# Splitting the last three contraction tiles of the experts' down projection into two fp32r parts

### Which function is being tuned?

```python
def swiglu(x, w_g, w_u, w_d):
    return (jax.nn.silu(x @ w_g) * (x @ w_u)) @ w_d

def moe_swiglu(x, w_router, b_router, w_g, w_u, w_d):
    logits = (x @ w_router).astype(jnp.float32) + b_router.astype(jnp.float32)
    top_v, top_i = lax.top_k(logits, TOP_K)
    top_w = jax.nn.softmax(top_v, axis=-1)
    ...
    y = jnp.zeros_like(x)
    for e in range(N_EXPERTS):
        y = y + combine[..., e:e + 1] * swiglu(x, w_g[e], w_u[e], w_d[e])
    return y
```

### What was edited?

Pieces 13 and 16 are split like all the others. `hth` and `htl` grow from 8 to 11 feature tiles and `ht32` goes. The split buffers are counted by the piece's own number, each slot of `eraw` is now released by VectorE's subtraction, and the orders of ScalarE and VectorE at the end of a turn have the two extra splits in them.

```diff
-F_SPLIT = 8
-SPLIT = [p for p in range(NPC) if p not in (13, 16)]
-NSP = len(SPLIT)
...
-        hth = at("hth", [P, F_SPLIT, CAP], F32R)
-        htl = at("htl", [P, F_SPLIT, CAP], F32R)
-        ht32 = at("ht32", [P, FET - F_SPLIT, CAP], F32)
+        hth = at("hth", [P, FET, CAP], F32R)
+        htl = at("htl", [P, FET, CAP], F32R)
... slot_free (SyncE)
-                if last in SPLIT:
-                    sp.wait_ge(e_lo, j * NSP + (SPLIT.index(last) + 1))
-                else:
-                    sp.wait_ge(e_used, j * NPC + (last + 1))
+                sp.wait_ge(e_lo, j * NPC + (last + 1))
... order of ScalarE at the end of a turn
                 hidden_high(4, j)
                 e_split(14, j)
                 hidden_high(5, j)
+                e_split(15, j)
+                xg_high(j + 1)
+                e_split(16, j)
+                y_out(0, j)
                 e_split(0, j + 1)
-                xg_high(j + 1)
-                y_out(0, j)
                 e_split(1, j + 1)
+                y_out(1, j)
                 e_split(2, j + 1)
-                y_out(1, j)
... order of VectorE at the end of a turn
+                hidden_low(4, j)
                 e_low(14, j)
+                hidden_low(5, j)
+                e_low(15, j)
+                xg_low(j + 1)
+                e_low(16, j)
                 e_low(0, j + 1)
-                xg_low(j + 1)
                 e_low(1, j + 1)
                 e_low(2, j + 1)
... piece (TensorE): every piece takes the former branch of the split ones
-                    else:
-                        pe.wait_ge(in_e[p % ERING], landed(p, j))
-                        for kk in range(kn):
-                            k = k0 + kk
-                            ins = mm(out, ht32[:, k - F_SPLIT, :], cols(eraw, p % ERING, kk), start=(k == 0),
-                                     stop=(k == last - 1))
...
-                pe.wait_ge(ht_hi, j * N_BLK + 6)
+                pe.wait_ge(ht_lo, j * N_BLK + 6)
                 piece(13)
```

More of the change, by code:

```diff
@@ L680, in _, with e_split @@
                 nc.scalar.activation(xrh[:, tt, :], X[:, tt, :], ACT.Copy).then_inc(xr_hi, 1)
-            def e_split(o, j):
-                p = SPLIT[o]
+            def e_split(p, j):
                 act.wait_ge(in_e[p % ERING], landed(p, j))
-                if o >= ESPL:
-                    act.wait_ge(e_used, j * NPC + (SPLIT[o - ESPL] + 1))
+                if p >= ESPL:
+                    act.wait_ge(e_used, j * NPC + (p - ESPL + 1))
                 elif not isinstance(j, int):
-                    act.wait_ge(e_used, (j - 1) * NPC + (SPLIT[o - ESPL] + 1))
+                    act.wait_ge(e_used, (j - 1) * NPC + (max(q for q in range(NPC) if q % ESPL == p) + 1))
                 n = (2 * blk(PIECES[p][1]) if PIECES[p][0] == "gu" else 4) * PIECES[p][3] * P
-                nc.scalar.activation(ewhi[:, o % ESPL, 0:n], eraw[:, p % ERING, 0:n], ACT.Copy).then_inc(e_hi, 1)
+                nc.scalar.activation(ewhi[:, p % ESPL, 0:n], eraw[:, p % ERING, 0:n], ACT.Copy).then_inc(e_hi, 1)
             for o in range(ESPL):
@@ L722, in hidden_high @@
                 n = blk(b)
-                dst = hth[:, 2 * b:2 * b + n, :] if 2 * b < F_SPLIT else ht32[:, 2 * b - F_SPLIT:2 * b - F_SPLIT + n, :]
-                nc.scalar.activation(dst, bank[B_HT[b % 2]][:, 0:n * CAP].rearrange("p (a n) -> p a n", a=n),
+                nc.scalar.activation(hth[:, 2 * b:2 * b + n, :], bank[B_HT[b % 2]][:, 0:n * CAP].rearrange("p (a n) -> p a n", a=n),
                                      ACT.Copy).then_inc(ht_hi, 1)
@@ L994, in x_low, with e_low @@
                 V.tensor_tensor(xrl[:, tt, :], X[:, tt, :], xrh[:, tt, :], ALU.subtract).then_inc(xr_lo, 1)
-            def e_low(o, j):
-                p = SPLIT[o]
+            def e_low(p, j):
                 n = (2 * blk(PIECES[p][1]) if PIECES[p][0] == "gu" else 4) * PIECES[p][3] * P
-                dve.wait_ge(e_hi, j * NSP + (o + 1))
-                V.tensor_tensor(ewlo[:, o % ESPL, 0:n], eraw[:, p % ERING, 0:n], ewhi[:, o % ESPL, 0:n],
+                dve.wait_ge(e_hi, j * NPC + (p + 1))
+                V.tensor_tensor(ewlo[:, p % ESPL, 0:n], eraw[:, p % ERING, 0:n], ewhi[:, p % ESPL, 0:n],
                                 ALU.subtract).then_inc(e_lo, 1)
@@ L1089, in hidden_low @@
                 dve.wait_ge(ht_hi, j * N_BLK + (b + 1))
-                V.tensor_tensor(htl[:, 2 * b:2 * b + 2, :],
-                                bank[B_HT[b % 2]][:, 0:2 * CAP].rearrange("p (a n) -> p a n", a=2),
-                                hth[:, 2 * b:2 * b + 2, :], ALU.subtract).then_inc(ht_lo, 1)
+                n = blk(b)
+                V.tensor_tensor(htl[:, 2 * b:2 * b + n, :],
+                                bank[B_HT[b % 2]][:, 0:n * CAP].rearrange("p (a n) -> p a n", a=n),
+                                hth[:, 2 * b:2 * b + n, :], ALU.subtract).then_inc(ht_lo, 1)
             dve.wait_ge(rt_tab, 1)
@@ L1480, in hidden_features @@
                         pe.wait_ge(ht_hi, j * N_BLK + (b - 1))
-                        pe.wait_ge(ht_lo, j * (F_SPLIT // 2) + (b - 1))
+                        pe.wait_ge(ht_lo, j * N_BLK + (b - 1))
                     for i in range(blk(b)):
@@ L1495, in cols @@
                         return t[:, s, 0:n * kn * P].rearrange("p (c n) -> p c n", c=n)[:, :, kk * P:(kk + 1) * P]
[L1497 to L1500, removed]
-                        for kk in range(kn):
-                            k = k0 + kk
[L1503 to L1506, removed]
-                    else:
-                        pe.wait_ge(in_e[p % ERING], landed(p, j))
-                        for kk in range(kn):
-                            k = k0 + kk
-                            ins = mm(out, ht32[:, k - F_SPLIT, :], cols(eraw, p % ERING, kk), start=(k == 0),
-                                     stop=(k == last - 1))
+                    pe.wait_ge(e_lo, j * NPC + (p + 1))
+                    ah, al = (xgh, xgl) if what == "gu" else (hth, htl)
+                    for kk in range(kn):
+                        k = k0 + kk
+                        wh, wl = cols(ewhi, p % ESPL, kk), cols(ewlo, p % ESPL, kk)
+                        mm(out, ah[:, k, :], wh, start=(k == 0), stop=False)
+                        mm(out, ah[:, k, :], wl, start=False, stop=False)
+                        ins = mm(out, al[:, k, :], wh, start=False, stop=(k == last - 1))
                     ins.then_inc(e_used, 1)
@@ L1520, in _ @@
                         hidden_features(p // 2 - 1)
-                pe.wait_ge(ht_lo, j * (F_SPLIT // 2) + 2)
+                pe.wait_ge(ht_lo, j * N_BLK + 2)
                 pe.wait_ge(e_y, j * 2 + 1)
@@ L1524, in _ @@
                 hidden_features(5)
-                pe.wait_ge(ht_lo, j * (F_SPLIT // 2) + 4)
+                pe.wait_ge(ht_lo, j * N_BLK + 4)
                 piece(12)
                 rows_to_features()
-                pe.wait_ge(ht_hi, j * N_BLK + 6)
+                pe.wait_ge(ht_lo, j * N_BLK + 6)
                 piece(13)
```

### Where does the old version spend its time?

One profiled execution on the slowest core, in us unless ns is written; L12 is line 12 of the kernel. 1 busy time (PEld: TensorE's weight loads), 2 busy tenths in 40 slices (PEclk: granted clock), 3 DMA queues, 4 the chain that ended last, 5 costly groups with the idle time before them and its releaser, 6 DMA issues.

```text
span 1716.0 us, 19792 instructions
## 1 busy us (share of the span) xinstructions
PE 1601.0 (93%) x7239; PEld 1276.8 (74%) x7239; DVE 1162.0 (68%) x1304; ACT 775.3 (45%) x990; POOL 215.7 (13%) x130
## 2 busy tenths in 40 slices
PE   7999999959999999989999999799999999999990
PEld 6877778748888888767777787777777777777770
DVE  6888747574444423489786475687777788877786
ACT  5344442232222221253444422266666667666661
POOL 0400006040000000055000061330000000000006
PEclk9999999979999999999999999599999999999995
DMA  5222232224454232212222224569999999999994
GB/s 202 74 99 74 74 110 87 86 74 162 157 196 147 97 124 95 78 62 93 80 74 78 107 86 174 188 236 385 358 357 356 353 362 384 357 355 354 351 348 159
DMA packets 134380, 325.69 MB, mean 190 GB/s; under 512 B 7984, under 2 KB 19632, under 8 KB 133808
## 3 DMA queue, kind: packets, MB, share of 16 engines
q1 hardware_dynamic: 125584, 292.36, 48.0%
q0 software_dynamic: 5296, 19.92, 3.0%
q10 hardware_dynamic: 3440, 12.58, 1.8%
HBM read 300.20 MB, written 24.64 MB: 189 GB/s over the span
## 4 chain that ended last, share of the span: by engine, by line
PE 67%; DMA 13%; DVE 12%; ACT 4%; issue 4%; ACTq 0%; SPq 0%; POOL 0%; DVEq 0%
PE bank L1255 14%; PE bank L1256 13%; PE bank L1257 13%; DMA eraw<-expert_gu 12%; PE bank L1281 4%; PE bank L1282 4%; PE bank L1283 4%; PE bank L1504 3%; PE bank L1506 3%; PE bank L1505 3%; ACT ewhi L691 2%; PE bank L1511 2%; DVE ewlo L1001 2%; DVE xtl L798 1%; PE bank L1355 1%
## 5 line engine op out<-in xcount | busy, mean ns | idle before, releaser
L1001 DVE TENSOR_TENSOR ewlo<-eraw,ewhi 128x2048 fp32r<-128x2048 f32 x168 | 384.9, 2291 | 114.1 <-ACT ewhi L691 113.6
L1255 PE MATMUL bank<-xth,whi 128*128 128x512 f32 x928 | 375.4, 405 | 28.6 <-DVE xtl L798 26.1
L782 DVE TENSOR_TENSOR wlo<-raw,whi 128x1024 fp32r<-128x1024 f32 x170 | 231.3, 1365 | 216.7 <-ACT whi L502 216.4
L691 ACT ACTIVATE ewhi<-eraw 128x2048 fp32r<-128x2048 f32 x168 | 321.6, 1916 | 121.3 <-DMA eraw<-expert_gu 79.6
L1256 PE MATMUL bank<-xtl,whi 128*128 128x512 f32 x928 | 364.4, 393 | 0.0
L1257 PE MATMUL bank<-xth,wlo 128*128 128x512 f32 x928 | 364.1, 392 | 0.0
L502 ACT ACTIVATE whi<-raw 128x1024 fp32r<-128x1024 f32 x170 | 178.3, 1051 | 136.5 <-PE bank L1283 123.9
L1255 PEld LDWEIGHTS bank<-xth,whi 128*128 128x128 f32 x928 | 175.8, 189 | 80.5 <-issue 38.1
L1504 PE MATMUL bank<-ewhi,xgh 128*128 128x512 f32 (+1 forms) x528 | 205.5, 389 | 1.6 <-DVE xgl L1074 1.6
L1256 PEld LDWEIGHTS bank<-xtl,whi 128*128 128x128 f32 x928 | 176.0, 190 | 39.1 <-issue 3.8
L1257 PEld LDWEIGHTS bank<-xth,wlo 128*128 128x128 f32 x928 | 175.8, 189 | 37.9
(11 more groups left out here) (226 smaller groups left out, 2245.1 us busy)
## 6 DMA issues: line engine op xcount, KB each, us to landing
eraw<-expert_gu SPq DMA_DIRECT2D x124, 1024.0 KB, 9.1
raw<-dense_w SPq DMA_DIRECT2D x170, 512.0 KB, 3.4
eraw<-expert_dn SPq DMA_DIRECT2D x44, 1024.0 KB, 11.1
eraw<-expert_dn SPq DMA_DIRECT2D x22, 768.0 KB, 10.1
item_rows<-zero POOLq DMA_DIRECT2D x8, 1024.0 KB, 4.5
rows<-item_rows ACTq DMA_DIRECT2D x11, 512.0 KB, 6.7
item_results<-yrows ACTq DMA_DIRECT2D x11, 512.0 KB, 7.5
lngb<-lnrow SPq DMA_DIRECT2D x4, 1024.0 KB, 5.5
```

What stands on the lines that cost most here:

```text
L691: nc.scalar.activation(ewhi[:, o % ESPL, 0:n], eraw[:, p % ERING, 0:n], ACT.Copy).then_inc(e_hi, 1)
L782: V.tensor_tensor(wlo[:, g % SPL, :], raw[:, g % RAW, :], whi[:, g % SPL, :], ALU.subtract).then_inc(lo_done, 1)
L1001: V.tensor_tensor(ewlo[:, o % ESPL, 0:n], eraw[:, p % ERING, 0:n], ewhi[:, o % ESPL, 0:n], ALU.subtract).then_inc(e_lo, 1)
L1255: mm(out, wh, xh, start=first, stop=False)
```

### What were the times without the change?

| what | value |
|---|---|
| median of three runs | 1718.58 us |
| the profiled execution's own time | 1717.8 us |
| its span in the profile | 1716.0 us |
| TensorE matmul busy | 1601.0 us (93%) |
| VectorE busy | 1162.0 us (68%) |
| ScalarE busy | 775.3 us (45%) |
| moved by DMA, mean over the span | 325.69 MB, 190 GB/s |
| DMA rate in the slices of the expert loop | 348 to 385 GB/s |

### What was predicted before the run?

Transfers at 386 GB/s bound a turn at 47.5 us, TensorE and VectorE close; 48.5 us taken. Ten turn ends at 2.3 us give 23 us, the last turn 1 us: 1718.6 - 24 = 1694.6 us, range 1685 to 1709.

### Faster or slower?

Change in run time: +0.59%.

The changed kernel takes 1728.24 us (median of five runs, 1726.57 to 1729.88) where the kernel before takes 1718.58 us: a ratio of 1.0059, 95% interval 1.0044 to 1.0073, so about 10 us slower. The profiled execution took 1729.88 us, its span is 1728.0 us.

What follows compares the result with a forecast made beforehand.

Steps and rivals of the forecast that it cites:

- Plain pieces cost TensorE more than split ones: Expert loop, TensorE: a plain three-tile piece costs 2.59 us, its nine fp32r passes 2.07 us; 1.0 us a turn less.
- The hole in the loads: Around each turn's end transfers drop for 5.6 us, waiting for slot 1; earlier release should close it, 3.1 us a turn.
- VectorE's added work fits: Two 1536-column subtractions and two small ones, about 4.1 us on 40.8 busy of 50.8, mostly in down projection's gaps.
- "I take 48.5 us" for a turn: Expert-loop turn, 50.8 us before: at least 47.5 us by transfers, 48.5 us with part of the gap lost to short waits.
- The way to slower that was named: Expert loop: VectorE's idle waits stay, its 4.1 us add to each turn, TensorE's 1.0 us comes off: 1753 us; slower 0.05.

### Why was the prediction wrong?

The prediction was 1695 us, range 1685 to 1709, with 0.90 on faster; 1728.24 us was measured. The main cause is the wrap of the ring of three split buffers, its step from one turn of the expert loop to the next: with 17 split pieces in a turn instead of 15 the ring no longer closes, piece 0 of the next turn waits for the buffer of piece 15, and TensorE stands still for 2.29 us in each turn. With a fourth buffer and all else as changed the kernel took 1697.48 us, 30.8 us less.

- **Plain pieces cost TensorE more than split ones (2.59 against 2.07 us).** Right: TensorE's busy time fell by 5.9 us over the span, and by 14.6 us with the fourth buffer, although it runs 66 more matmuls.
- **The hole in the loads.** The prediction said that the slot held by the plain piece makes it and that an earlier release closes it, worth 3.1 us a turn. The release was right, and in these runs it closed the hole where the wrap's wait was away as well. In the changed kernel the load queue waits for VectorE's subtractions only, and ScalarE's waits for loads, 82.1 us in 450 us before, are gone; but a stretch of 4 us at 148 GB/s remains in the turn. It costs nothing there, because TensorE paces the turn and the loads are ahead. With the fourth buffer and the same release the slowest 4 us of a turn moved 287 to 309 GB/s (five turns), and a hundred microseconds of the loop 376 GB/s on average.
- **VectorE's added work fits.** Right. With the fourth buffer VectorE was busy 91.5 us of 100, and the kernel was faster than before by 21 us, although TensorE still waited 0.9 us a turn for one of the added subtractions.
- **"I take 48.5 us" for a turn.** This is the step that failed. It took the three rates (transfers 47.5 us, TensorE and VectorE close to that) and an allowance of 1 us for "short waits", and did not follow the buffers through the turn's end. A turn close to it, 48.9 us, was measured only where the fourth buffer took the wrap's wait away; there the gain was 1.9 us a turn where 2.3 had been forecast. The changed kernel's turn is 51.5 us. The diff showed it: the index went from a count of split pieces, 15 in a turn, to the piece's number, 17 in a turn, both modulo 3, and the wait of piece 0 became the last piece with its remainder, 15, where it had been piece 12. A wait for the piece five back became one for the piece two back.
- **A second wait**, 0.86 us a turn, was not foreseen either: the low part of the last hidden block, now needed by piece 13, stood behind a 2.29 us subtraction on VectorE. With that order swapped, and the wrap's wait as it was, the changed kernel took 1720.88 us, 7.4 us less.
- **The way to slower that was named**, VectorE's 4.1 us adding to each turn for 1753 us, is not what happened. The slower side came from a wait and not from work: the kernel before, with the waits and the order of the wrap put in and no work added, took 1725.98 us.

The account in the traces agrees. Ten turns, from the first row load in the loop to the eleventh, took 507.9 us before, 518.6 us after and 489.5 us with the fourth buffer. So the change with a ring that closes gives 18.4 us back, and the wrap takes 29.1 us away: in net 10.7 us, against 9.7 us between the medians. Of the 29.1 us, ten wraps at 2.6 us are 26 us: 2.29 us idle, and a first product whose 0.50 us are 0.27 more than the usual distance of 0.23. The other 3 are two turns in which TensorE's clock fell after the wait.

The Trainium skill, on the page "Perfetto Trace Analysis", section "Optimization Strategy", says that a gap which repeats on the engine that should be saturated can mean too little memory for the next tile, by the number of buffers or the size of tiles. This case's trace agrees: the gap repeats nine times in 450 us at 2.29 us, and another buffer removes it. What these runs show beyond that: the number of buffers was enough inside the turn, where no such gap stood, and short only where the ring wraps.

### What carries over to other kernels?

When a change alters how many items go through a ring in one pass of a loop, divide: if the number of buffers doesn't divide it, and the buffer's index starts again with every pass, the lookahead at the wrap falls to the remainder (17 pieces in three buffers leave two, so two back instead of three), and once per pass the wait can show on the engine that should be saturated. Count the lookahead in the time that the consumer spends on the pieces ahead, not in pieces: two short pieces (2.9 us here) hide less of a 4.2 us split than two long ones. And where rates say that every engine is close to the bound, an allowance for waits is not enough: follow one buffer across the seam of the loop, release by release.

### What did the runs show of the hardware?

Two of ten turns of the changed kernel's profiled execution were 1.6 us longer than the rest (row loads at 1438.22 and 1491.33 us, 53.1 us apart, the usual distance being 51.5). Stretches of the changed kernel in the longer turn:

```profile
1477.00:1479.00 2.00, 0.91 (x4) 0.78 (x5) 2.00 (x2) 2.00 (x3) 0.00 (x0) 1.00 0.98 371
1479.00:1481.00 2.00, 2.00 (x8) 1.58 (x7) 2.00 (x2) 1.04 (x1) 0.00 (x0) 0.65 0.72 82
1481.00:1483.00 2.00, 2.00 (x7) 1.51 (x6) 1.44 (x1) 0.66 (x1) 0.00 (x0) 0.50 1.05 417
1483.00:1485.00 2.00, 2.00 (x10) 1.67 (x9) 0.71 (x1) 1.26 (x1) 0.00 (x0) 0.99 1.04 404
```

TensorE had been idle at the wrap and had just begun piece 0 when its granted clock fell from 1.00 to 0.50, from 2.4 to 1.2 GHz, and the distance between two matmuls went from 0.23 to 0.43 us until about 1483 us. So the wait cost once more in these turns, about 3 us in all. The other turns had the same wait and kept the clock; with the fourth buffer the granted clock stayed at 1.00 in every 100 us from 1180 to 1580 us. The changed kernel with the last hidden block moved ahead of a split has the same wait of 2.29 us, and there the clock fell in five of the ten turns, every second one, each 1.6 to 1.7 us longer than its neighbours (52.0 against 50.4 us). With a wait of 1.76 us, in the kernel before with the wrap's waits put in, no turn was longer. What picks the turns, the runs don't show.

A plain fp32 contraction tile of 512 columns shows as two instructions 0.43 us apart, 0.86 us in all (six of them in 2.59 us for a piece of three tiles), against 3 x 0.23 = 0.69 us for the three fp32r products: splitting is the cheaper way on TensorE itself.
